# Projections and merge gates as three products of rounded parts, with a share of the remainders written by GpSimd

## The chip, the cores and the metric

The program runs on one core of one Trainium2 chip. Its time is the device time of one execution in microseconds (us). Everything is 32-bit; the changed kernel also uses the rounded 32-bit type fp32r as an operand of matrix products.

## The reference

Two transformer blocks run one after the other on the same 256 tokens of width 2048. What the change touches lies in the first block and in the vectors that modulate the second. Cut to that:

```python
def first_block(x, ...):
    hn = rms_norm(h, ln_gain[l])
    z = split_columns(hn @ w_in[l] + b_in[l])
    y_a = rglru_branch(z['lru_x'], ...) * jax.nn.silu(z['lru_gate'])
    q_b = rms_norm(split_heads(z['nsa_q'], NSA_HEADS), nsa_q_gain[l])
    ...
    y_b = nsa_branch(q_b, k_c, v_c, k_s, v_s, k_w, v_w, g_b) * jax.nn.silu(z['nsa_gate'])
    y_c = fox_branch(rms_norm(...fox_q), rms_norm(...fox_k), ...fox_v, log_f) * jax.nn.silu(z['fox_gate'])
    mg = jax.nn.sigmoid(z['merge']).reshape(b, s, N_BRANCH, D_MODEL)
    merged = (mg[:, :, 0] * (y_a @ w_branch[l, 0]) + mg[:, :, 1] * (y_b @ w_branch[l, 1])
              + mg[:, :, 2] * (y_c @ w_branch[l, 2]))
    h = h + merged @ w_out[l]
    ...
def second_block(x, c, ctx, c_ctx, w_mod, b_mod, ...):
    mod = (silu(c) @ w_mod[i] + b_mod[i])
    mod_c = silu(c_ctx) @ w_mod[i] + b_mod[i]
    sh1, sc1, g1, sh2, sc2, g2 = split(mod, 6)          # of mod_c the first two are used
    h, hc = modulate(x, norm1_w[i], sh1, sc1), modulate(ctx, norm1_w[i], shc1, scc1)
    y = token_mixer(h, hc, ...)                         # latent attention and a delta net
    x = x + g1 * y
    x = x + g2 * peer_ffn(modulate(x, norm2_w[i], sh2, sc2), ...)   # retrieved experts
    return rmsnorm(x, final_norm_w)
```

## The kernel before

Activations lie with features on the partitions: `hn` is 16 pieces of 128 features by 256 tokens. All weights stream through `ring`, four slots (`SLOTS`) of 3072 words per partition. SyncE (SP) issues every load, in an order fixed in the code, from one queue: an instruction that waits there holds all that stand behind it.

**Stage z** (from 49 to 584 us). The 77 column blocks of the first projections are each one weight block of 128x2048 (1 MB) in the first 2048 columns of slot b % 4. TensorE (PE) multiplies it by `hn` in 16 plain 32-bit matmuls of 256 columns (`gemm_block`, L272) into bank b % 4, and ScalarE (ACT) moves the bank to `z` (`evacuate`, L653). Beside it VectorE (DVE) works on 77 of the 96 chunks of `w_mod` for the second block (`modulation`, L676): for each chunk two scalar_tensor_tensor over 128x2048, one per conditioning vector, each with a sum along the row. These chunks, 1 MB each, lie in the third 1024 columns of the slots, two at a time (`mod_slots`). SP's order is z(0), mod(0), z(1), mod(1), and so on (L2917, then `load_mod`, L665). z(b) waits until block b-4 is multiplied; mod(k) waits until chunk k-2 is used (`mod_used`).

**The window** (from 584 to about 1066 us). The branches follow: a linear recurrence (LRU) of 8 rounds and its tail, the root-mean-square norms of queries and keys (QK, 7 rounds), turns and compression, then 8 heads of block-sparse attention (NSA) and 8 heads of forgetting attention (FOX). Between the branches' small products PE works off the 48 blocks of the merge gates, 16 matmuls each over `hn` (`gate_units`, L745), and ACT keeps each (`keep_gate`, L771). Gates 0 to 8 stand in the LRU rounds, 9 and 10 in the tail, 11 to 17 in QK, 18 to 20 in turns and compression, 21 to 30 in NSA, 31 to 38 in FOX, and 39 to 47 stand alone at the end. Their weights come through the same ring.

In each LRU round DVE makes the next round's convolution (L786, L789) and this round's decay (L796 to L805). In QK ACT takes the root (L892) and DVE the reciprocal (L912) and the scaling (L916). In each NSA or FOX head DVE masks the scores, takes maxima and weights, and multiplies the output into the gate (`y`, L1163 and L1270).

Of the kernel before, what the change touches and what calls it, by code (L numbers as in the profile page):

```python
# [7 lines left out]
F32 = mybir.dt.float32  # L8
# [61 lines left out]

GATES_FIRST, GATES_TAIL, GATES_QK, GATES_TURN, GATES_CMP, GATES_NSA, GATES_FOX, GATES_REST = 0, 9, 11, 18, 19, 21, 31, 39
# [25 lines left out]
class Steps:  # L97


    def __init__(self, sem, names):  # L100
        self.sem, self.names = sem, names
        assert len(set(names)) == len(names), names

    def at(self, name, it=0):
        return it * len(self.names) + (self.names.index(name) + 1)


class Stage:
# [11 lines left out]
    def finished(self, eng):  # L120

        for s in self.steps.values():
            eng.wait_ge(s.sem, self.rounds * len(s.names))


class Do:
# [60 lines left out]
def build(nc: bass.Bass, a: dict):  # L187
    with ExitStack() as ctx:
# [7 lines left out]
        ring = ctx.enter_context(nc.sbuf_tensor("ring", [P, SLOTS, SLOTW], F32))  # L196
# [5 lines left out]
        x = sb("x", D * T // P)  # L202
# [60 lines left out]
        gates_kept = new_sem("merge_gates_kept")  # L263

# [14 lines left out]
        def stage(name, rounds, **names):  # L279
            S[name] = Stage(new_sem, name, rounds, **names)  # L280
            return S[name]


        def norm_stage(name, rounds, chunks, extra_act=""):
            return stage(name, rounds, act="squares root", pe="sums", dve="inverse " + " ".join(
                f"scaled{c}" for c in range(chunks)))
# [53 lines left out]
        def softplus_act(do, t1):  # L340
# [4 lines left out]
        HN, ZAT = 0, 4096  # L345
        TMP = ZAT + N_Z * T
# [14 lines left out]
        root = cut(TMP + 4096 + DC * T, T)  # L361
# [15 lines left out]
        st_qk = stage("qk", N_QK // 4, act="root", pe="sums0 sums1", dve="inverse " + " ".join(f"scaled{c}" for c in range(4)))  # L377
# [42 lines left out]
            act="q " + " ".join(f"e{b}{t}" for b, t in BR) + " et0 et1 ctk",  # L420
# [13 lines left out]
        st_fox = stage("fox", BC, act="q v e0 e1 etk", pe="s c turned o",  # L434
# [19 lines left out]
        st_e = norm_stage("norm_e", 1, DC)  # L454
# [25 lines left out]
        st_gain = stage("gain", 1, dve=f"mod0_0 mod0_1 first half_g1 cond_silu mod{N_Z}_0 mod{N_Z}_1 second", act="cond_tanh")  # L480
        st_n2 = [norm_stage(f"norm2_{s}", 1, DC) for s in range(2)]
# [3 lines left out]
        st_cq = norm_stage("norm_cq", 1, 4)  # L485
        st_ckv = norm_stage("norm_ckv", 1, 2)
# [103 lines left out]
        st_np = norm_stage("norm_p", 1, DC)  # L590
# [40 lines left out]
        st_nf = norm_stage("norm_f", 1, DC)  # L631
# [35 lines left out]
        def modulation(dve, first, last, silu, junk):  # L667

            def chunk(k, u, landings):
                dve.wait_ge(mod_landed[u], landings * 16)  # L670
                if not (isinstance(k, int) and k == 0):

                    dve.wait_ge(mod_used, k)
                for c in range(2):
                    half_of = lambda v: v[:, c, :].rearrange("p (b n) -> p b n", b=2)
                    done = nc.vector.scalar_tensor_tensor(out=half_of(junk), in0=mod_slots[u], scalar=1.0, in1=half_of(silu),  # L676
                                                          op0=ALU.mult, op1=ALU.mult, accum_out=modv[:, k, c:c + 1])
                done.then_inc(mod_used, 1)
            k = first
            if k % 2:  # L680
                chunk(k, 1, k // 2 + 1)
                k += 1
            for u in range(2):
                chunk(k + u, u, k // 2 + 1)
            pairs_ = (last - k) // 2
            with dve.Fori(k // 2 + 1, k // 2 + pairs_) as i:
                for u in range(2):
                    chunk(i * 2 + u, u, i + 1)
            if (last - k) % 2:
                chunk(last - 1, 0, (last - 1) // 2 + 1)  # L690
            dve.wait_ge(mod_used, last)

        def mod_biased(do, first, last):

            for c in range(2):
                v = modv[:, first:last, c]
                do(f"mod{first}_{c}", nc.vector.scalar_tensor_tensor(out=v, in0=v, scalar=0.5, in1=par("b_mod", first, last - first), op0=ALU.mult, op1=ALU.add))
# [21 lines left out]

        def n1_act(act):  # L720
            barrier(act, "pre")
            norm_act(act, st_n1, 0, xc, sq, root, bank(4, 0, T), T, 1.0 / D)
            evacuate(act, "z", lambda i: z[:, i, :], lambda i: par("b_in", i))

        def n1_pe(pe):
            norm_pe(pe, st_n1, 0, sq, bank(4, 0, T), DC)
            barrier(pe, "norm_x")
            gemm(pe, "z", DC, lambda k: hn[:, k, :])

        def n1_dve(dve):  # L730
            norm_dve(dve, st_n1, 0, lambda c: xc[:, c, :], lambda c: hn[:, c, :], root, lambda c: par("ln_gain", c), DC)
            modulation(dve, 0, N_Z, silu1, junk1)


        def gate_units(pe, first, count):

            for n in range(first, first + count):
                i, k = divmod(n, DC)
                slot = window_at["mg", i] % SLOTS
                if k == 0:  # L740
                    pe.wait_ge(landed[slot], (window_at["mg", i] // SLOTS + 1) * 16)
                    if i >= 2:

                        pe.wait_ge(gates_kept, i - 1)
                last = nc.tensor.matmul(bank(2 + i % 2, 0, T), ring[:, slot, k * P:(k + 1) * P], hn[:, k, :], start=(k == 0), stop=(k == DC - 1))  # L745
# [22 lines left out]
        def keep_gate(act, i):  # L768

            act.wait_ge(weights_used, window_at["mg", i] + 1)  # L770
            nc.scalar.activation(gate_homes[i], bank(2 + i % 2, 0, T), ACT.Tanh, bias=half("b_merge", i), scale=0.5).then_inc(gates_kept, 1)  # L771

        def lru_dve(dve):
# [34 lines left out]

            conv(0)
            for c in range(BC):  # L810
# [7 lines left out]
            do("drive", nc.vector.scalar_tensor_tensor(out=zu, in0=lru_m, scalar=0.5, in1=zu, op0=ALU.mult, op1=ALU.mult))  # L818
            do.own()
# [7 lines left out]
            do.end()  # L827

        def lru_act(act):
            do = Do(act, st_lam, "act")  # L830
            softplus_act(do, lt1)

            keep_gate(act, 0)
# [40 lines left out]
        def qk_act(act):  # L874
# [9 lines left out]
            for it in range(n):  # L884
# [7 lines left out]
                do("root", nc.scalar.activation(qk_root[:, it % 2, :], ps[:, b:b + 2, :].rearrange("p b n -> p (b n)"), ACT.Sqrt, bias=par("eps"), scale=1.0 / P))  # L892
# [15 lines left out]
        def qk_dve(dve):  # L908
            for it in range(N_QK // 4):
                do, r = Do(dve, st_qk, "dve", it), qk_root[:, it % 2, :]  # L910
                do.wait("act", "root")
                do("inverse", nc.vector.reciprocal(r, r))  # L912
                do.own()
# [4 lines left out]
                do.end()  # L918

# [48 lines left out]
        def cmp_dve(dve):  # L968
            barrier(dve, "turn")

            def kv(it):
# [3 lines left out]
                for h in range(2):  # L975
                    for g in range(2):
# [11 lines left out]
            rounds(dve, 2, kv)  # L988
            do = Do(dve, st_cmp2, "dve")
# [4 lines left out]
            do.end()  # L994

# [134 lines left out]
        def nsa_dve(dve):  # L1130
            barrier(dve, "cmp2", "gates1")

            def head(h, g):
# [30 lines left out]
                do.end()  # L1164
            for g in range(2):
# [1992 lines left out]
```

## Time and profile before

| | |
|---|---|
| Median of 3 runs | 5012.19 us (lowest 5006.86) |
| Profiled execution | 5008.28 us, of it 5006.4 us of span |
| PE busy | 4576.1 us (91%) |
| DVE busy | 2506.5 us (50%) |
| ACT busy | 1424.7 us (28%) |
| GpSimd (POOL) busy | 0.2 us, 4 instructions |

The busy time is that of the engine's own instructions; PE's matmuls are pipelined. "The chain that ended last" gives 63% of the span to PE, 15% of it to L272, the line of all blocks of projections. Stage z is 535 us of the span and the window some 480 us; what comes after (the output projection, the gate, the second block with its experts) is not changed but for a reload of `x`, shorter work on the last 19 chunks of `w_mod`, and the semaphores that norms count on.

### The profile page before, as it was taken

The page shows a single profiled execution, that of the slowest core. Times are in us where ns is not written, and L with a number is a line of the kernel's source. Part 1 is how long each engine was busy: PE and PEld are TensorE (multiplying, and loading weights), DVE is VectorE, ACT ScalarE, POOL GpSimd, SP SyncE. Part 2 cuts the span into 40 slices and gives each one's busy share as a digit, 9 for nine tenths or more (in the row PEclk, how much of TensorE's full clock was granted, in tenths as well). Part 3 has the DMA queues.
Part 4 walks back from the last instruction along what each step waited for, and adds up shares of the span by engine and source line. Part 5 has one row for each costly group of instructions (what it writes and reads, how often), then busy time and mean ns, then how long its engine had stood idle before and what let it go on. Part 6 is the DMA issues. An engine that isn't in the chain of part 4 may idle for free.

```text
span 5006.4 us, 57535 instructions
## 1 busy us (share of the span) xinstructions
PE 4576.1 (91%) x22736; PEld 3778.7 (75%) x22736; DVE 2506.5 (50%) x4265; ACT 1424.7 (28%) x2544; POOL 0.2 (0%) x4
## 2 busy tenths in 40 slices
PE   6999989999985999998999998909799999999997
PEld 5888877888873458667887887809688888888886
DVE  5666572301013324345776111089566666666665
ACT  1000142200002001234443100117455555555553
POOL 0000000000000000000000000000000000000000
PEclk9999999999997999998999999959899999999999
DMA  7888533245323434120000353302554455554552
GB/s 274 306 305 304 214 130 135 101 135 167 135 101 151 151 116 144 68 87 8 1 1 1 139 164 126 128 7 105 210 199 192 187 212 214 202 200 187 197 214 84
DMA packets 135081, 751.61 MB, mean 150 GB/s; under 512 B 12256, under 2 KB 29792, under 8 KB 66144
## 3 DMA queue, kind: packets, MB, share of 16 engines
q1 hardware_dynamic: 134880, 748.79, 40.6%
q8 instruction: 144, 2.36, 0.2%
q14 instruction: 57, 0.47, 0.0%
HBM read 729.86 MB, written 18.87 MB: 150 GB/s over the span
## 4 chain that ended last, share of the span: by engine, by line
PE 63%; DVE 6%; ACT 2%; issue 1%; DMA 1%; DVEq 0%; SPq 0%; ACTq 0%
PE ps L272 15%; PE ps L2665 14%; PE ps L2641 10%; PE ps L2643 5%; PE ps L759 4%; PE ps L2349 2%; PE ps L2580 1%; PE ps L2179 1%; PE ps L2182 1%; PE ps L2572 1%; PE ps L2170 1%; PE ps L299 1%; PE ps L2228 1%; DVE area L309 1%; PE ps L2227 0%
## 5 line engine op out<-in xcount | busy, mean ns | idle before, releaser
L272 PE MATMUL ps<-area,ring 128*128 128x256 f32 (+1 forms) x5280 | 1283.4, 406 | 50.0 <-ACT area L1413 22.1
L272 PEld LDWEIGHTS ps<-area,ring 128*128 128x128 f32 x5280 | 1006.1, 191 | 327.3 <-issue 201.9
L2641 PE MATMUL ps<-hp_parts,pieces 128*128 128x512 f32 x2048 | 728.7, 400 | 33.3 <-DVE pieces L2737 33.3
L2665 PE MATMUL ps<-pieces,gact_parts 128*128 128x512 f32 x3072 | 706.2, 391 | 5.3 <-issue 2.8
L2665 PEld LDWEIGHTS ps<-pieces,gact_parts 128*128 128x128 f32 x3072 | 576.3, 188 | 127.0 <-DVE pieces L2737 3.7
L676 DVE SCALAR_TENSOR_TENSOR area<-ring,area 128x2048 f32<-128x2048 f32 x192 | 432.4, 2289 | 315.0 <-DMA ring<-w_mod_dram 314.7
L2643 PE MATMUL ps<-hp_parts,pieces 128*128 128x256 f32 x2048 | 576.8, 282 | 0.0
L2737 DVE TENSOR_TENSOR pieces<-ring,pieces 128x512 fp32r<-128x512 f32 x512 | 353.4, 691 | 308.9 <-ACT pieces L2682 308.9
L2641 PEld LDWEIGHTS ps<-hp_parts,pieces 128*128 128x128 f32 x2048 | 386.8, 189 | 129.7 <-issue 25.7
L2682 ACT ACTIVATE pieces<-ring 128x512 fp32r<-128x512 f32 x512 | 323.1, 632 | 400.0 <-PE ps L2643 312.8
L2737 DVE TENSOR_TENSOR pieces<-area,pieces 128x512 fp32r<-128x512 f32 x512 | 352.5, 689 | 162.2 <-ACT pieces L2682 153.5
L2682 ACT ACTIVATE pieces<-area 128x512 fp32r<-128x512 f32 x512 | 322.1, 630 | 312.7 <-PE ps L2665 201.2
L2643 PEld LDWEIGHTS ps<-hp_parts,pieces 128*128 128x128 f32 x2048 | 388.9, 190 | 1.2
L745 PE MATMUL ps<-area,ring 128*128 128x256 f32 x1536 | 341.7, 380 | 0.6 <-ACT area L653 0.6
L745 PEld LDWEIGHTS ps<-area,ring 128*128 128x128 f32 x1536 | 289.6, 190 | 43.0 <-issue 4.3
L759 PE MATMUL ps<-area,ring 128*128 128x256 f32 x1024 | 231.5, 385 | 0.0
L759 PEld LDWEIGHTS ps<-area,ring 128*128 128x128 f32 x1024 | 196.1, 193 | 33.2 <-issue 6.9
L653 ACT ACTIVATE area<-ps,params 128x256 f32 (+1 forms) x77 | 36.5, 474 | 506.5 <-PE ps L272 506.5
L2762 DVE TENSOR_TENSOR area<-area,ps 128x512 f32<-128x512 f32 x256 | 164.5, 684 | 3.9 <-PE ps L2665 3.6
L1289 PE MATMUL ps<-area,ring 128*128 128x256 f32 x768 | 165.9, 379 | 0.0
L1289 PEld LDWEIGHTS ps<-area,ring 128*128 128x128 f32 x768 | 145.9, 190 | 19.8
L299 PE MATMUL ps<-area,consts 128*128 128x256 f32 (+1 forms) x204 | 61.7, 472 | 90.6 <-ACT area L290 90.6
(410 smaller groups left out, 4218.0 us busy)
## 6 DMA issues: line engine op xcount, KB each, us to landing
ring<-u_dram SPq DMA_DIRECT2D x128, 1024.0 KB, 7.0
area<-v_dram SPq DMA_DIRECT2D x128, 1024.0 KB, 8.5
ring<-w_mod_dram SPq DMA_DIRECT2D x96, 1024.0 KB, 7.0
ring<-w_mg_dram SPq DMA_DIRECT2D x80, 1024.0 KB, 4.8
ring<-w_z_dram SPq DMA_DIRECT2D x77, 1024.0 KB, 4.9
ring<-w_branch_dram SPq DMA_DIRECT2D x80, 512.0 KB, 3.5
ring<-w_out_dram SPq DMA_DIRECT2D x32, 1024.0 KB, 4.8
ring<-w_y_dram SPq DMA_DIRECT2D x20, 1024.0 KB, 4.8
```

Of the source, the lines that this page charges most:

```text
L272: last = nc.tensor.matmul(bank(slot, 0, n) if out is None else out, ring[:, slot, k * P:(k + 1) * P], rhs(k), start=(k == 0), stop=(k == k ...
L299: last = nc.tensor.matmul(sums, ones, squares[:, c, :], start=(c == 0), stop=(c == chunks - 1))
L676: done = nc.vector.scalar_tensor_tensor(out=half_of(junk), in0=mod_slots[u], scalar=1.0, in1=half_of(silu), op0=ALU.mult, op1=ALU.mult, ac ...
L745: last = nc.tensor.matmul(bank(2 + i % 2, 0, T), ring[:, slot, k * P:(k + 1) * P], hn[:, k, :], start=(k == 0), stop=(k == DC - 1))
L759: last = nc.tensor.matmul(bank(6 + i % 2, 0, T), ring[:, slot, k * P:(k + 1) * P], hcat[:, 0, k, :], start=(k == 0), stop=(k == DC - 1))
L1289: last = nc.tensor.matmul(bank(4 + u % 4, 0, T), ring[:, slot, k * P:(k + 1) * P], z[:, y + k, :], start=(k == 0), stop=(k == BC - 1))
L2641: both = nc.tensor.matmul(bank(s).rearrange("p (a t) -> p a t", t=T), piece[:, b, 0, k * P:(k + 1) * P], hp2[:, :, c, :], start=(c == 0), ...
L2643: last = nc.tensor.matmul(bank(s, 0, T), piece[:, b, 1, k * P:(k + 1) * P], hp2[:, 0, c, :], start=False, stop=(c == DC - 1))
L2665: last = nc.tensor.matmul(out, gact[:, k, ga, s, t * P:(t + 1) * P], piece[:, b, va, :], start=(s == 0 and w == 0), stop=(s == GROUP - 1 a ...
L2682: nc.scalar.activation(piece[:, n % NPIECES, 0, :], source, ACT.Copy).then_inc(rounded, 1)
L2737: nc.vector.tensor_tensor(piece[:, b, 1, :], source, piece[:, b, 0, :].bitcast(F32), ALU.subtract).then_inc(remainders, 1)
L2762: last = nc.vector.tensor_tensor(y, y, bank(4 + 2 * (dc % 2) + t), ALU.add)
```

## The change

Both kinds of block, the 77 of z and the 48 gates, are multiplied as three products. ACT copies the weights to fp32r in two halves of 128x1024 (`round_z` L754, `round_gate` L836); the remainder, weight minus rounded weight, is written over the weight as fp32r. In z DVE writes the remainder of the first half (`split_z`, L759) and GpSimd that of the second (`n1_pool`, L764, 77 instructions); for the gates DVE writes both (`split_gate`, L842). `hn` is rounded by ACT (four pieces, L775) and its remainder taken by DVE (four pieces, L812) once. PE then adds rounded by rounded, rounded by remainder and remainder by rounded: 48 fp32r matmuls of 256 columns for each block in place of 16 plain ones (`three_products`, L787 to L789). The rounded `hn` takes the place of `x`, which is loaded again before the output projection.

Of `w_mod`, the chunks whose second conditioning vector the block doesn't use get one scalar_tensor_tensor in place of two: of the 77 in stage z, every second one up to chunk 62, 32 in all, gets two. The first writes its junk to banks 4 to 7, the second to the chunk itself. In QK the root is a logarithm and an exponential on ACT and DVE's reciprocal goes. Copies of queries and values on ACT go in NSA and FOX.

```diff
+        def round_z(act, b):
+            act.wait_ge(landed[b % SLOTS], (b // SLOTS + 1) * 16)
+            if b >= SLOTS:
+                act.wait_ge(weights_used, b - SLOTS + 1)
+            for q in range(2):
+                nc.scalar.activation(z_rounded[(2 * b + q) % 8], raw_piece(b, q), ACT.Copy).then_inc(weights_rounded, 1)
+
+        def split_z(dve, b):
+            dve.wait_ge(weights_rounded, 2 * b + 1)
+            nc.vector.tensor_tensor(rest_piece(b, 0), raw_piece(b, 0), z_rounded[2 * b % 8].bitcast(F32), ALU.subtract).then_inc(weights_split, 1)
+
+        def n1_pool(pool):
+            for b in range(N_Z):
+                pool.wait_ge(weights_rounded, 2 * b + 2)
+                nc.gpsimd.tensor_tensor(rest_piece(b, 1), raw_piece(b, 1), z_rounded[(2 * b + 1) % 8].bitcast(F32), ALU.subtract).then_inc(second_half_split, 1)
+
+        Z_AHEAD = 3
 
         def n1_act(act):
...
-            evacuate(act, "z", lambda i: z[:, i, :], lambda i: par("b_in", i))
...
+            for b in range(N_Z):
+                act.wait_ge(weights_used, b + 1)
+                nc.scalar.activation(z[:, b, :], bank(b % SLOTS, 0, T), ACT.Identity, bias=par("b_in", b)).then_inc(evacuated, 1)
+                if b + Z_AHEAD < N_Z:
+                    round_z(act, b + Z_AHEAD)
...
         def n1_dve(dve):
             norm_dve(dve, st_n1, 0, lambda c: xc[:, c, :], lambda c: hn[:, c, :], root, lambda c: par("ln_gain", c), DC)
-            modulation(dve, 0, N_Z, silu1, junk1)
-
+            split_z(dve, 0)
...
+            for b in range(1, Z_AHEAD):
+                split_z(dve, b)
+            for b in range(N_Z):
+                mod_chunk(dve, b, silu1)
+                if b + Z_AHEAD < N_Z:
+                    split_z(dve, b + Z_AHEAD)
...
             for c in range(BC):
                 if c + 1 < BC:
                     conv(c + 1)
                 chunk(c)
+                split_gate(dve, c + 2)
...
                 do("y", nc.vector.tensor_tensor(y, y, bank(4, 0, T), ALU.mult))
                 do.end()
+                for i in range(PER_NSA * h // DC, PER_NSA * (h + 1) // DC):
+                    split_gate(dve, GATES_NSA + i + 2)
...
                 y = z[:, h + Z_FG, :]
                 do("y", nc.vector.tensor_tensor(y, y, bank(5, 0, T), ALU.mult))
                 do.end()
+                split_gate(dve, GATES_FOX + h + 2)
```

How the order on the engines moves is shown at three places. First DVE, from the last piece of `hn` on, before (L309 is the norm's scaling, L676 the work on a chunk of `w_mod`):

```order
L309 SCALAR_TENSOR_TENSOR area<-x,params,area 128x256 x15
L676 SCALAR_TENSOR_TENSOR area,mod<-ring,area 128x2048 [waits mod_landed_0]
L676 SCALAR_TENSOR_TENSOR area,mod<-ring,area 128x2048
L676 SCALAR_TENSOR_TENSOR area,mod<-ring,area 128x2048 [waits mod_used,mod_landed_1]
L676 SCALAR_TENSOR_TENSOR area,mod<-ring,area 128x2048
```

The same place after (L759 is `split_z`, L812 the remainder of `hn`, L707 and L710 the two halves of the work on a chunk):

```order
L337 SCALAR_TENSOR_TENSOR area<-x,params,area 128x256 x15
L759 TENSOR_TENSOR ring_rounded<-ring,z_rounded 128x1024 [waits weights_rounded]
L812 TENSOR_TENSOR hn_rest<-area,x_rounded 128x1024 [waits hn_split_act_steps] x4
L759 TENSOR_TENSOR ring_rounded<-ring,z_rounded 128x1024 [waits weights_rounded] x2
L707 SCALAR_TENSOR_TENSOR ps,mod<-ring,area 128x2048 [waits mod_landed_0]
L710 SCALAR_TENSOR_TENSOR ring,mod<-ring,area 128x2x1024
L759 TENSOR_TENSOR ring_rounded<-ring,z_rounded 128x1024 [waits weights_rounded]
L707 SCALAR_TENSOR_TENSOR ps,mod<-ring,area 128x2048 [waits mod_used,mod_landed_1]
L759 TENSOR_TENSOR ring_rounded<-ring,z_rounded 128x1024 [waits weights_rounded]
L707 SCALAR_TENSOR_TENSOR ps,mod<-ring,area 128x2048 [waits mod_used,mod_landed_0]
```

Seven instructions now stand ahead of the first chunk, and between chunk b and chunk b+1 DVE takes the remainder of block b+3, which waits until ACT has rounded it.

Second SP's queue at the start of z, after (the lines L3051 and L697 are L2917 and L665 of before; the sequence is the same in both):

```order
L3051 DMA ring<-w_z_dram 128x2048
L697 DMA ring<-w_mod_dram 128x2x1024
L3051 DMA ring<-w_z_dram 128x2048
L697 DMA ring<-w_mod_dram 128x2x1024
L3051 DMA ring<-w_z_dram 128x2048
L697 DMA ring<-w_mod_dram 128x2x1024 [waits mod_used]
L3051 DMA ring<-w_z_dram 128x2048
L697 DMA ring<-w_mod_dram 128x2x1024 [waits mod_used]
```

Nothing moved here: the load of block 3 stands behind the load of chunk 2, which waits for chunk 0 on DVE.

Third DVE between two heads of NSA, after (L1289 is `y`, L1263 the masking of the next head's scores; before, the row of L842 is not there and the others stand in the same order):

```order
L1286 TENSOR_SCALAR area<-area 128x15
L1289 TENSOR_TENSOR area<-area,ps 128x256
L842 TENSOR_TENSOR ring_rounded<-ring,ring_rounded 128x1024 x2
L1263 SCALAR_TENSOR_TENSOR area<-ps,consts 128x384 x2
L1266 SCALAR_TENSOR_TENSOR area<-ps,consts 128x2x15
```

The two halves of a gate's remainder are taken between a head's output and the next head's scores.

## Rows read from the trace of the kernel before

**Rows 1.** Windows: us; busy (count) per engine; PE clock, DMA share, GB/s.
```profile
49.00:584.00 535.00, 533.99 (x2464) 469.46 (x2464) 347.92 (x311) 36.50 (x77) 0.00 (x0) 1.00 0.80 296
...
62.00:66.00 4.00, 4.00 (x21) 3.51 (x20) 1.96 (x3) 0.47 (x1) 0.00 (x0) 1.00 1.03 411
```

**Rows 2.** SP's waits, 0 to 600: line, waited for, total us, times, longest.
```profile
SPq L2917 <- PE ps L272: 382.2, 72, 5.8
SPq L665 <- DVE area L676: 71.0, 13, 44.9
```

**Rows 3.** Timeline, first chunk: start us, us, engine, line, operation, [idle before <-releaser].
```profile
49.14 2.28 DVE L676 SCALAR_TENSOR_TENSOR area<-ring,area 128x2048 f32<-128x2048 f32 x1
51.35 2.29 DVE L676 SCALAR_TENSOR_TENSOR area<-ring,area 128x2048 f32<-128x2048 f32 x1
53.57 0.08 DVE L676 DVE_READ_ACCUMULATOR area<-ring,area 128x1 f32 x1
53.68 0.55 SPq L665 DMA_DIRECT2D ring<-w_mod_dram  x1
54.27 0.60 SPq L2917 DMA_DIRECT2D ring<-w_z_dram  x1
...
59.12 2.29 DVE L676 SCALAR_TENSOR_TENSOR area<-ring,area 128x2048 f32<-128x2048 f32 x1 [0.85 <-DMA ring<-w_mod_dram]
```

**Rows 4.** DMA issues, 53.5 to 55: size, last number us to landing.
```profile
ring<-w_mod_dram SPq DMA_DIRECT2D x1, 1024.0 KB, 5.2
ring<-w_z_dram SPq DMA_DIRECT2D x1, 1024.0 KB, 7.1
```

**Rows 5.** Groups of ACT, 600 to 760: count | busy us, mean ns | idle before.
```profile
L880 ACT ACTIVATE area<-area 128x1024 f32<-128x1024 f32 x7 | 7.2, 1047 | 3.7 <-DVE area L1187 3.7
...
L892 ACT ACT_TABLE_LOAD x7 | 9.0, 1283 | 0.1
...
L892 ACT ACTIVATE area<-ps,params 128x1024 f32<-128x1024 f32 x7 | 7.8, 1114 | 1.8 <-PE ps L904 1.7
```

**Rows 6.** Groups of DVE by form: a subtraction of rounded parts in the experts.
```profile
L2752 DVE TENSOR_TENSOR gact_parts<-ring,gact_parts 128x1024 fp32r<-128x1024 f32 x32 | 39.0, 1218 | 1.1 <-ACT gact_parts L2704 1.1
```

**Rows 7.** Timeline of PE, products of rounded parts in the experts.
```profile
3700.35 0.28 PE L2643 MATMUL ps<-hp_parts,pieces 128*128 128x256 f32 x1
3700.47 0.40 PE L2641 MATMUL ps<-hp_parts,pieces 128*128 128x512 f32 x1
```

**Rows 8.** Timeline of DVE, LRU's first two rounds.
```profile
592.62 0.35 DVE L796 TENSOR_SCALAR area<-area 128x256 f32<-128x256 f32 x1 [0.43 <-ACT area L840]
...
597.12 1.52 DVE L789 SCALAR_TENSOR_TENSOR area<-area,params 128x255 f32<-128x255 f32 x3
...
600.39 0.35 DVE L796 TENSOR_SCALAR area<-area 128x256 f32<-128x256 f32 x1 [1.75 <-ACT area L840]
```

**Rows 9.** Timeline of QK: two gates kept, and a reciprocal.
```profile
699.92 0.47 ACT L771 ACTIVATE area<-ps,halves 128x256 f32<-128x256 f32 x1 [3.48 <-PE ps L745]
...
703.80 6.55 DVE L912 RECIPROCAL area<-area 128x1024 f32<-128x1024 f32 x1 [0.36 <-ACT area L892]
...
708.55 0.47 ACT L771 ACTIVATE area<-ps,halves 128x256 f32<-128x256 f32 x1 [3.48 <-PE ps L745]
```

**Rows 10.** Timeline of DVE in NSA, from one head's `y` to the next's.
```profile
866.93 0.42 DVE L1163 TENSOR_TENSOR area<-area,ps 128x256 f32<-128x256 f32 x1 [5.28 <-PE ps L1124]
868.79 1.02 DVE L1137 SCALAR_TENSOR_TENSOR area<-ps,consts 128x384 f32<-128x384 f32 x2 [1.44 <-PE ps L1105]
...
880.96 0.42 DVE L1163 TENSOR_TENSOR area<-area,ps 128x256 f32<-128x256 f32 x1 [5.28 <-PE ps L1124]
```

**Rows 11.** Timeline of DVE in FOX, the same.
```profile
994.07 0.42 DVE L1270 TENSOR_TENSOR area<-area,ps 128x256 f32<-128x256 f32 x1 [4.44 <-PE ps L1237]
...
996.23 0.74 DVE L1253 SCALAR_TENSOR_TENSOR area<-ps,area,consts 128x128 f32<-128x128 f32 x2 [1.35 <-PE ps L1227]
...
1004.14 0.42 DVE L1270 TENSOR_TENSOR area<-area,ps 128x256 f32<-128x256 f32 x1 [4.45 <-PE ps L1237]
```

More of the change, by code:

```diff
@@ L665, in load_mod, with mod_chunk @@
             sp.dma_start(mod_slots[u % 2], a["w_mod"][k].rearrange("p (b n) -> p b n", b=2)).then_inc(mod_landed[u % 2], 16)
[L667 to L691, printed above, removed]
+        def mod_chunk(dve, n, silu):
+            k, slot = MOD_ORDER[n], mod_slots[n % 2]
+            half_of = lambda v: v.rearrange("p (b n) -> p b n", b=2)
+            dve.wait_ge(mod_landed[n % 2], (n // 2 + 1) * 16)
+            if n:
+                dve.wait_ge(mod_used, n)
+            done = nc.vector.scalar_tensor_tensor(out=mod_junk, in0=slot, scalar=1.0, in1=half_of(silu[:, 0, :]),
+                                                  op0=ALU.mult, op1=ALU.mult, accum_out=modv[:, k, 0:1])
+            if k < 2 * DC:
+                done = nc.vector.scalar_tensor_tensor(out=slot, in0=slot, scalar=1.0, in1=half_of(silu[:, 1, :]),
+                                                      op0=ALU.mult, op1=ALU.mult, accum_out=modv[:, k, 1:2])
+            done.then_inc(mod_used, 1)
         def mod_biased(do, first, last):
-            for c in range(2):
+            for c in range(2 if first == 0 else 1):
+                last = last if c == 0 else 2 * DC
                 v = modv[:, first:last, c]
@@ new lines, in n1_act, with three_products @@
+            for b in range(N_Z):
[3 more added lines that the diff above has]
+                    round_z(act, b + Z_AHEAD)
+        def three_products(pe, out, rounded, rest, k, first, last):
+            nc.tensor.matmul(out, rounded, hn_rounded[:, k, :], start=first, stop=False)
+            nc.tensor.matmul(out, rounded, hn_rest[:, k, :], start=False, stop=False)
+            return nc.tensor.matmul(out, rest, hn_rounded[:, k, :], start=False, stop=last)
@@ L738, in gate_units @@
                 i, k = divmod(n, DC)
[L739 to L745, printed above, removed]
+                q, c = divmod(k, 8)
+                if k == 0 and i >= 2:
+                    pe.wait_ge(gates_kept, i - 1)
+                if c == 0:
+                    pe.wait_ge(weights_split, N_Z + 2 * i + q + 1)
+                last = three_products(pe, bank(2 + i % 2, 0, T), gate_rounded(2 * i + q)[:, c * P:(c + 1) * P],
+                                      rest_piece(window_at["mg", i], q)[:, c * P:(c + 1) * P], k, k == 0, k == DC - 1)
                 if k == DC - 1:
@@ L827, in lru_dve @@
             do.end()
+            for i in range(GATES_QK, GATES_QK + 2):
+                split_gate(dve, i)
         def lru_act(act):
@@ L831, in lru_act @@
             softplus_act(do, lt1)
+            for i in range(2):
+                round_gate(act, i)
             keep_gate(act, 0)
@@ L1298, in merge_dve @@
         def merge_dve(dve):
+            for i in range(GATES_REST + 2, N_GATES):
+                split_gate(dve, i)
             barrier(dve, "fox")
@@ L2924, in _ @@
             store_sp(sp)
+        @block.gpsimd
+        def _(pool):
+            n1_pool(pool)
         @block.tensor
```

175 lines of the change are left out of this document (129 added, 46 removed).

## The prediction

> **What bounds the kernel now.** I read the windows first, to see which engine fills stage z. From 49 to 584 us PE is busy 533.99 of 535 us with 2464 matmul records at full clock [rows 1]: 77 blocks at 534/77 = 6.94 us. DVE has 347.92 us of work there and ACT 36.50, so neither sets the pace. Next SP's waits: it stands mostly for PE to free a slot (382.2 us in 72 waits), but 13 waits, 71.0 us in all and 44.9 the longest, are for DVE to free a chunk of `w_mod` [rows 2]. The timeline of the first chunk shows what such a wait holds up [rows 3]: DVE ends chunk 0 at 53.65, SP issues the load of chunk 2 at 53.68 and only then, at 54.27, the load of block 3, whose slot had been free from the start. The reader is to see that SP's one queue ties z's loads to DVE's chunks. Before, this costs little, for PE waits for DVE nowhere in z.
>
> **The change in stage z.** In the new order DVE takes the remainder of block b+3 between chunk b and chunk b+1, and SP's order is as before. That closes a ring of waits in each block: chunk b ends; SP issues the load of chunk b+2, then that of block b+3; it lands; ACT rounds its first half; DVE subtracts; only then chunk b+1 can start. No part overlaps with another, for every one waits for the one before it. Priced from rows:
>
> - End of chunk to the issue of z: 54.27 - 53.65 = 0.62 us [rows 3].
> - Issue to landing: 7.1 us, with the 1 MB of the chunk beside it [rows 4], as it will be each time.
> - From a landing to the engine that waits: the chunk issued at 53.68 lands 5.2 later, at 58.88, and DVE starts at 59.12 [rows 3, 4], so 0.24.
> - Rounding 128x1024 on ACT: 1.05 [rows 5], from a copy-like activation of that shape.
> - Subtraction 128x1024 to fp32r on DVE: 1.22 [rows 6], and 0.05 for each of two hand-overs.
>
> This is 10.33 us. To it comes the next chunk: one scalar_tensor_tensor, 2.30, or two, 53.65 - 49.14 = 4.51 [rows 3]. The period is 12.63 or 14.84 us, against 6.94 now. From the end of chunk 0 to that of chunk 73 there are 31 double and 42 single chunks: 31 x 14.84 + 42 x 12.63 = 990.5. Chunk 0 ends 7 x 1.22 = 8.5 later than now, as three remainders of blocks and four of `hn` stand ahead of it: 62.2. Chunk 73 ends at 1052.7, the last remainder is ready 10.33 later, at 1063.0, and PE needs one block more.
>
> A block on PE: an fp32r matmul of 256 columns takes 3700.47 - 3700.35 = 0.12 us from start to start [rows 7]; with 0.117, inside the rounding of that row, 48 take 5.62. The bounds are half a plain matmul's pass, 6.94/64 = 0.108, and 0.126; none matters in z, for a block at half clock, 11.2, is still shorter than the shortest period. z ends at about 1069. Then chunks 74 to 76 and, behind the load of chunk 76, the first gate's weights: the first decay in LRU (592.62 now, [rows 8]) starts at about 1087.7. **Stage z: +495.1 us.**
>
> GpSimd's subtraction stands off this ring: only PE waits for it, and PE has 12.6 us a block. I cost it at nothing beside DVE and ACT. If that cover is gone, see the first rival. The saved reading of `w_mod` (45 scalar_tensor_tensor fewer, 2.29 us each) is inside the periods above.
>
> **The change in the window.** Each gate takes 6.94 - 5.62 = 1.3 us less on PE but 2 x 1.05 more on ACT and 2 x 1.22 = 2.44 more on DVE, so what counts is which engine sets each branch.
>
> - LRU: DVE's chain from the decay at 592.62 to the end of the convolution at 597.12 + 1.52 is 6.02; with 2.44 it is 8.46 against a period of 7.77 (592.62 to 600.39) [rows 8]. Seven rounds give +4.8; the last, which makes no convolution, gives 1.3 back: +3.5.
> - LRU's tail: three more remainders on the chain of DVE, 7.3, less 1.3 of PE for a gate: +6.0.
> - QK: now 8.62 a round (699.92 to 708.55) with the last reciprocal of 6.55 as a tail [rows 9]. After, ACT sets it: a square 1.05, two table loads 2.57, logarithm 1.11, exponential 1.05, two roundings 2.10, a kept gate 0.47 [rows 5, 9] are 8.35. Seven rounds give -1.9; of the tail 6.55 goes, and exponential and its table load, 2.33, come in: -4.2. Together -6.
> - Turns and compression: three gates, PE sets them: -3.9.
> - NSA: from `y` at 866.93 the next scores are masked at 868.79, after 1.44 idle; two subtractions in between put that at about 869.6 [rows 10]: +0.8 for each of 8 heads of 14.03. Two heads carry a second gate: 2.44 more each. +11.3.
> - FOX: 2.44 more, of which the idle 1.35 before the masking takes in most [rows 11]; I take +1.2 for each of 8 heads of 10.07: +10.
> - The last nine gates alone on PE: 9 x 1.3 = -11.6.
>
> Sum of the window: **+9.3 us**; bounds -30, if DVE's and ACT's additions all find idle time (the gates' 48 x 1.3 less what stays), and +50, if 2.44 falls whole on the chain in 20 places.
>
> Edits costed at nothing: `x` loaded again (2 MB, 14 us or more of branch blocks cover it, else +5 at most), fewer scalar_tensor_tensor later on (DVE isn't the bound there; nothing to -20), norm semaphores shared, unrolled loops.
>
> **Sum.** 495.1 + 9.3 = 504.4; on the profiled execution's 5008.28 us that is 5513; the median of the runs lies 3.9 above that execution, so I put the forecast at **5515 us**, 10% slower. It is the ring that I am unsure of by size: half a microsecond of the landing time is 73 x 0.5 = 36 us. Its own range is 5465 to 5560.
>
> **The rivals.**
>
> 1. *GpSimd and DVE can't run beside each other.* Then GpSimd's subtraction, released 1.05 after DVE's, gets in between remainder and chunk, and adds its length to each period: 74 x 1.22 = 90 us if it is as long as DVE's [rows 6]; 74 x 2.29 = 169 if it is as long as a DVE operation over as many elements as it reads one after the other, 2 x 1024 [rows 3]. 5605 to 5685. Nothing in the trace of before speaks for or against it: GpSimd does no tensor work in it. It costs only if GpSimd gets in first: its half is rounded 1.05 after DVE's, and DVE's subtraction takes 1.22 [rows 5, 6], which leaves it 0.17 us; if the chunk is first, GpSimd works in DVE's wait for the next landing, and nothing is lost. That is why it stands behind the forecast. The Trainium skill, "SBUF — State Buffer", section "Who interferes with whom", says that DVE and GpSimd share a pair of ports under an exclusive lock. "GPSIMD Engine Reference", section "Performance versus the Vector engine", lists 4497 ns for GpSimd's subtraction-like operation over 2048 elements; half of it, 2.25 us, is an estimate for this one, and by it the time would be 5515 + 74 x 2.25 = 5680. No run here shows it yet. Chance 0.36.
> 2. *The other side: z's loads don't stand behind the chunks.* If SP passes on z(b+3) while mod(b+2) waits, the ring is open and PE sets z: 77 x 5.62 = 433 instead of 534, -101; the first products start some 14 later (rounding, seven subtractions); with +9.3 in the window 5008 - 101 + 14 + 9 = 4930, 1.6% faster. The transfers would want 2.1 MB in 5.62 us, 373 GB/s; 411 were reached for 4 us [rows 1]. It decides at the point where SP issues z(b+3) before chunk b's end. Against it: 53.65, 53.68, 54.27 in that order [rows 3], and the 13 waits [rows 2]. Chance 0.04.
> 3. *The change doesn't do what it says:* three products are no cheaper in time than two passes each, so that a matmul of 256 fp32r columns costs as much as one plain pass, 0.217. Then a block is 10.4 us, still inside the period in z, but 48 gates cost 3.5 more each: +166, 5680. Against it stand the 0.12 us [rows 7]. Chance 0.05.
>
> **How the numbers follow.** The ring as priced, 0.55: 5515. The range 5465 to 5705 holds the ring with its bounds, the first rival with both ends and the third; outside are the second rival and a ring that is off by more than a microsecond, some 0.17 together. A measurement of this kernel can tell about 2%, 100 us, from no change. Only the second rival and a ring that is mostly open somewhere lie within 2% or better: faster 0.01, same 0.04, slower 0.95.
>
> **What would show it.** In the changed kernel SP's waits for DVE at the load of a chunk (L697) come once for each block; DVE waits at L759 for ACT, and ACT for the landing, some 8 us in each period; the periods alternate 12.6 and 14.8 up to chunk 62 and are 12.6 after it; PE is busy about 430 of 1020 us in z, and its granted clock may fall in the gaps without effect. If the scalar_tensor_tensor or the subtraction of DVE are longer than 2.29 and 1.22 while GpSimd works, the first rival is right. LRU rounds of 8.5, heads of 14.8 and 11.3 would bear out the window. The forecast is wrong if two loads of 1 MB land much sooner than 7.1 us, or if SP's queue doesn't hold z behind a chunk.

## The result, and the profile after

The changed kernel takes 5687.25 us (median of 4 runs, 5685.68 to 5688.98) against 5009.73 before; the ratio is 1.1355, interval 1.1332 to 1.1377. One of the four runs before took 12268 us; that slow run stands outside the ratio. The changed kernel is 13.5% slower, inside the range and at the upper end of the first rival (5605 to 5685), not at the likeliest case (5515). Its profiled execution has a span of 5683.7 us, 677.3 longer than before.

The windows of the changed kernel, with the columns of [rows 1]: stage z, then LRU's rounds, NSA, FOX and the last nine gates.

```profile
58.00:1215.00 1157.00, 602.27 (x3691) 589.25 (x3689) 495.32 (x291) 175.77 (x225) 191.19 (x76) 0.72 0.36 135
1239.00:1309.00 70.00, 47.64 (x324) 45.21 (x323) 49.45 (x75) 28.34 (x53) 0.00 (x0) 0.84 0.40 145
...
1486.00:1596.00 110.00, 93.72 (x674) 87.59 (x672) 50.05 (x136) 44.95 (x132) 0.00 (x0) 0.94 0.24 82
1612.00:1696.00 84.00, 64.09 (x477) 60.79 (x477) 41.14 (x93) 27.63 (x58) 0.00 (x0) 0.94 0.27 90
1696.00:1750.00 54.00, 54.00 (x445) 53.51 (x445) 19.08 (x17) 18.27 (x24) 0.00 (x0) 1.00 0.45 154
```

Where PE filled stage z before, it is now busy 602 of 1157 us at a granted clock of 0.72, and the transfers run at 135 instead of 296 GB/s. No engine is full, as must be where the work waits in a ring. SP's waits show who holds the loads (compare [rows 2], where PE did):

```profile
SPq L697 <- DVE ps L707: 572.1, 43, 13.6
SPq L697 <- DVE ring L710: 528.6, 32, 55.5
```

SP stands 1101 of 1215 us at the load of a chunk, 75 times, and never for PE to free a slot of z. One pass of the ring, from one remainder to the next, in the timeline of DVE, GpSimd, ACT and SP (the rows of four engines in order of time, PE's left out):

```profile
387.12 1.22 DVE L759 TENSOR_TENSOR ring_rounded<-ring,z_rounded 128x1024 fp32r<-128x1024 f32 x1 [9.20 <-ACT z_rounded L754]
...
388.11 2.46 POOL L764 TENSOR_TENSOR ring_rounded<-ring,z_rounded 128x1024 fp32r<-128x1024 f32 x1 [14.55 <-ACT z_rounded L754]
388.26 4.46 DVE L707 SCALAR_TENSOR_TENSOR ps<-ring,area 128x2048 f32<-128x2048 f32 x1
...
392.64 0.14 DVE L707 DVE_READ_ACCUMULATOR ps<-ring,area 128x1 f32 x1
392.81 0.55 SPq L697 DMA_DIRECT2D ring<-w_mod_dram  x1
...
393.89 0.34 SPq L3051 DMA_DIRECT2D ring<-w_z_dram  x1
...
400.41 2.00 ACT L754 ACTIVATE z_rounded<-ring 128x1024 fp32r<-128x1024 f32 x2 [12.02 <-DMA ring<-w_z_dram]
401.50 1.23 DVE L759 TENSOR_TENSOR ring_rounded<-ring,z_rounded 128x1024 fp32r<-128x1024 f32 x1 [8.72 <-ACT z_rounded L754]
```

The chunk ends at 392.78, its successor's load is issued at 392.81 and z's only at 393.89; the block lands 6.5 us later (the group below), ACT rounds, and DVE, which had waited 8.72 us, subtracts at 401.50. This period is 14.38 us. From chunk 0 to chunk 73 the periods with one operation have a mean of 14.58, those with two 16.76. The landing in this pass (over all passes z's loads have a median of 7.0):

```profile
ring<-w_mod_dram SPq DMA_DIRECT2D x1, 1024.0 KB, 5.1
ring<-w_z_dram SPq DMA_DIRECT2D x1, 1024.0 KB, 6.5
```

The second thing to see is the 4.46. The chunk's first operation, 2.29 us long in [rows 3], began 0.15 us after GpSimd's and ended 2.15 after it. The groups of DVE in the changed kernel, 0 to 1300 us, each form apart:

```profile
L707 DVE SCALAR_TENSOR_TENSOR ps<-ring,area 128x2048 f32<-128x2048 f32 x77 | 337.1, 4378 | 3.2 <-DMA ring<-w_mod_dram 3.1
L759 DVE TENSOR_TENSOR ring_rounded<-ring,z_rounded 128x1024 fp32r<-128x1024 f32 x77 | 94.2, 1225 | 660.3 <-ACT z_rounded L754 660.3
L710 DVE SCALAR_TENSOR_TENSOR ring<-ring,area 128x2048 f32<-128x2048 f32 x32 | 75.2, 2350 | 0.0
```

L707, which comes next to GpSimd's instruction, takes 4378 ns in the mean; L710, the same operation right behind it, 2350; before, both took 2289.

### The profile page after: what moved, and what is told of

Its sections match the earlier page's. It is cut to its first block, busy times and chain, and to the rows that moved or that the text cites. A ratio compares the mean times of both kernels' runs of the same rounds, so it can differ in the third digit from the quotient of the medians.

```text
span 5683.7 us, 61390 instructions
## 1 busy us (share of the span) xinstructions
PE 4612.5 (81%) x24736; PEld 3903.4 (69%) x24736; DVE 2690.1 (47%) x4306; ACT 1664.1 (29%) x2781; POOL 198.4 (3%) x81
## 4 chain that ended last, share of the span: by engine, by line
PE 55%; DVE 5%; ACT 2%; issue 1%; DMA 1%; DVEq 0%; SPq 0%; ACTq 0%
PE ps L300 13%; PE ps L2795 12%; PE ps L2771 9%; PE ps L2773 4%; PE ps L869 4%; PE ps L2479 2%; PE ps L2309 1%; PE ps L2312 1%; PE ps L2710 1%; PE ps L2702 1%; PE ps L2300 1%; PE ps L327 1%; PE ps L2358 1%; DVE area L337 0%; PE ps L2357 0%
## 5 line engine op out<-in xcount | busy, mean ns | idle before, releaser
L787 PE MATMUL ps<-x_rounded,z_rounded 128*128 128x256 f32 x1232 | 426.3, 346 | 571.4 <-ACT area L781 554.7
L300 PE MATMUL ps<-area,ring 128*128 128x256 f32 (+1 forms) x2816 | 749.4, 429 | 41.0 <-ACT area L1541 22.1
L300 PEld LDWEIGHTS ps<-area,ring 128*128 128x128 f32 x2816 | 536.6, 191 | 253.8 <-issue 192.5
L787 PEld LDWEIGHTS ps<-x_rounded,z_rounded 128*128 128x128 f32 x1232 | 307.3, 249 | 584.6 <-ACT area L781 567.5
L789 PE MATMUL ps<-x_rounded,ring_rounded 128*128 128x256 f32 x2000 | 634.1, 317 | 0.0
L707 DVE SCALAR_TENSOR_TENSOR ps<-ring,area 128x2048 f32<-128x2048 f32 x96 | 380.8, 3967 | 185.6 <-DMA ring<-w_mod_dram 185.4
L789 PEld LDWEIGHTS ps<-x_rounded,ring_rounded 128*128 128x128 f32 x2000 | 458.6, 229 | 0.0
L754 ACT ACTIVATE z_rounded<-ring 128x1024 fp32r<-128x1024 f32 x154 | 154.1, 1048 | 967.0 <-DMA ring<-w_z_dram 967.0
L788 PE MATMUL ps<-hn_rest,z_rounded 128*128 128x256 f32 x1232 | 414.3, 336 | 0.0
L759 DVE TENSOR_TENSOR ring_rounded<-ring,z_rounded 128x1024 fp32r<-128x1024 f32 x77 | 94.2, 1225 | 660.3 <-ACT z_rounded L754 660.3
L788 PEld LDWEIGHTS ps<-hn_rest,z_rounded 128*128 128x128 f32 x1232 | 306.6, 249 | 0.0
L787 PE MATMUL ps<-x_rounded,ring_rounded 128*128 128x256 f32 x768 | 233.1, 303 | 34.9 <-DVE ring_rounded L842 34.9
```

The costliest lines, as they stand in the source:

```text
L300: last = nc.tensor.matmul(bank(slot, 0, n) if out is None else out, ring[:, slot, k * P:(k + 1) * P], rhs(k), start=(k == 0), stop=(k == k ...
L707: done = nc.vector.scalar_tensor_tensor(out=mod_junk, in0=slot, scalar=1.0, in1=half_of(silu[:, 0, :]), op0=ALU.mult, op1=ALU.mult, accum_ ...
L754: nc.scalar.activation(z_rounded[(2 * b + q) % 8], raw_piece(b, q), ACT.Copy).then_inc(weights_rounded, 1)
L787: nc.tensor.matmul(out, rounded, hn_rounded[:, k, :], start=first, stop=False)
L788: nc.tensor.matmul(out, rounded, hn_rest[:, k, :], start=False, stop=False)
L789: return nc.tensor.matmul(out, rest, hn_rounded[:, k, :], start=False, stop=last)
```

## The experiments

Two theories were to be told from their rivals. The ring: z's loads wait in SP's queue behind a chunk that waits for the block before. The exclusion: GpSimd's subtraction and DVE's operations on two operands in SBUF don't run beside each other. All kernels start from the changed one. The edits are shown shortened, some in words.

**Loads one block ahead.**

```diff
+  # load_z(b): wait until block b - 4 is multiplied, then issue the load of block b
+  for b in range(Z_LEAD):                 # Z_LEAD = 1
+      load_z(b)
+  for b in range(count):
+      if b + Z_LEAD < count:
+          load_z(b + Z_LEAD)
+      load_mod(sp, b, b)
```

> The changed kernel, with one edit: SP issues the load of block b+1 of z ahead of the load of chunk b, so that z's loads run one block further ahead of the chunks. Theory (ring through SP's queue): one pass of the ring now spans two chunks, so the period falls from 14.6 and 16.8 us to DVE's own work (subtraction 1.22 and chunk 4.46 or 6.8) or half the ring, 7 to 8.5 us; stage z falls from 1157 us to 520 to 650 and the whole to 5050 to 5180. Rival (the landing or the transfer rate sets the period, whatever SP's order): the period stays over 12 us and the whole over 5500.

5155 us, 1.0296 of before (1.0266 to 1.0326). Nothing else was changed and 532 us went: the ring is most of the loss. Stage z ended at 685 instead of 1215. GpSimd still costs:

```profile
L707 DVE SCALAR_TENSOR_TENSOR ps<-ring,area 128x2048 f32<-128x2048 f32 x77 | 273.0, 3545 | 3.2 <-DMA ring<-w_mod_dram 3.0
L759 DVE TENSOR_TENSOR ring_rounded<-ring,z_rounded 128x1024 fp32r<-128x1024 f32 x77 | 160.1, 2081 | 130.4 <-ACT z_rounded L754 130.4
```

Here, too, the mean of the subtraction rises, to 2081 ns: where the order of the two engines shifts, another instruction is held.

**Both halves on DVE.**

```diff
   def split_z(dve, b):
-      dve.wait_ge(weights_rounded, 2 * b + 1)
-      nc.vector.tensor_tensor(rest_piece(b, 0), raw_piece(b, 0), ...)
+      for q in range(2):
+          dve.wait_ge(weights_rounded, 2 * b + q + 1)
+          nc.vector.tensor_tensor(rest_piece(b, q), raw_piece(b, q), ...)
-  n1_pool(pool)
```

> The changed kernel, but DVE writes both halves of the remainder in z and GpSimd does nothing. Theory (GpSimd and the chunk's scalar_tensor_tensor exclude each other): the first operation of a chunk falls from 4.46 to 2.29 us, the second subtraction adds 1.17, so the periods fall by 1.0 to 13.6 and 15.7, 74 of them 74 us: about 5610. Rival (the chunk is slow because it writes to PSUM beside PE, or for another reason than GpSimd): it stays at 4.46, and the period rises by 1.2: about 5775.

5611 us (1.1207, 1.1174 to 1.1239): more work on DVE, in a ring in which every microsecond of DVE counts, and 76 us less. The groups of this kernel:

```profile
L760 DVE TENSOR_TENSOR ring_rounded<-ring,z_rounded 128x1024 fp32r<-128x1024 f32 x154 | 181.7, 1222 | 663.7 <-ACT z_rounded L754 663.7
L707 DVE SCALAR_TENSOR_TENSOR ps<-ring,area 128x2048 f32<-128x2048 f32 x77 | 176.6, 2293 | 3.0 <-DMA ring<-w_mod_dram 2.9
```

The operation that writes to PSUM is back at 2293 ns, so the write to PSUM is not what stretched it.

**GpSimd later.**

```diff
   pool.wait_ge(weights_rounded, 2 * b + 2)
+  if b >= 3:
+      pool.wait_ge(mod_used, b - 1)
```

> The changed kernel, with one added wait: GpSimd takes the remainder of block b only when chunk b-2 is done, that is, in the time in which DVE waits for the next landing. Its work is the same, moved by some 3 us. Theory (exclusion): the chunk's first operation takes 2.29, the periods fall by 2.17 to 12.4 and 14.6, in all 160 us: about 5525. Rival (the stretch has another cause, or GpSimd's work costs something wherever it stands): no change, 5687.

5527 us (1.104, 1.1008 to 1.1072), 160 less, with GpSimd's 77 instructions all still there. The timelines of GpSimd and of DVE, one pass:

```profile
390.74 2.35 POOL L766 TENSOR_TENSOR ring_rounded<-ring,z_rounded 128x1024 fp32r<-128x1024 f32 x1 [12.11 <-DVE ring L710]
```

```profile
386.10 2.29 DVE L707 SCALAR_TENSOR_TENSOR ps<-ring,area 128x2048 f32<-128x2048 f32 x1
388.31 0.14 DVE L707 DVE_READ_ACCUMULATOR ps<-ring,area 128x1 f32 x1
388.31 2.28 DVE L710 SCALAR_TENSOR_TENSOR ring<-ring,area 128x2048 f32<-128x2048 f32 x1
...
399.43 1.23 DVE L759 TENSOR_TENSOR ring_rounded<-ring,z_rounded 128x1024 fp32r<-128x1024 f32 x1 [8.83 <-ACT z_rounded L754]
```

In DVE's wait GpSimd's work costs nothing; beside DVE's work its 2.46 us cost 2.17. That is exclusion, not a common slowing: GpSimd's instruction itself takes 2.35 here and 2.46 beside DVE. This kernel is also the likeliest case of the prediction, made real: 5527 against 5515. Two misses partly cancel in it: LRU's first decay is 6 us sooner than priced (1081.3, not 1087.7), and the window is 20 longer.

**Ring open and GpSimd out.** The first experiment with `Z_LEAD = 2`, and the second's edit.

> Both at once: SP issues z's loads two blocks ahead of the chunks, and DVE writes both halves of the remainder. Theory (ring and exclusion are the whole loss in z): DVE sets the pace with 2.44 + 2.29 or 4.58 us, in the mean 5.9 a block, z takes about 460 us against 535 in the kernel before; with the window's loss of some 33 us and a longer start the whole is 4970 to 5010. Rival (the transfers, 2.1 MB a block, or ACT set it): 6.5 to 8 us a block, 5040 to 5150.

4969 us (0.9924, 0.9895 to 0.9953): faster than before. The window of stage z:

```profile
58.00:500.00 442.00, 436.86 (x3688) 435.28 (x3686) 415.29 (x367) 178.29 (x226) 0.00 (x0) 1.00 0.94 354
```

PE is busy 437 of 442 us at the full granted clock, 5.7 us a block: three products do pay, 535 us become 442. I had DVE as the limit at 5.9; it is at 415 of 442, and the transfers at 94% of their engines' time. So the two mechanisms together are the whole loss in z, and the bound moves back to PE.

**Ring open and GpSimd in.** The changed kernel with SP's order alone edited, `Z_LEAD = 2`.

> The changed kernel with GpSimd's remainders as they are, and SP's order alone edited: z's loads two blocks ahead of the chunks (the ring is open, as in the run at 4968 us that had both halves on DVE). Theory (GpSimd's 2.46 us exclude DVE's subtraction and chunk): DVE and GpSimd share one interface, 1.22 + 2.46 + 2.29 or 4.58 us, in the mean 6.9 a block, 533 us for z: about 5040. Rival (GpSimd's work is a help once nothing waits on the ring: DVE has 4.5 us a block, PE sets it at 5.6): 4950.

5020 us (1.0024, 1.0015 to 1.0034), between the two expectations and nearer to the exclusion: 51 us slower than with GpSimd out. Stage z ended at 551 instead of 500. Its groups of DVE:

```profile
L707 DVE SCALAR_TENSOR_TENSOR ps<-ring,area 128x2048 f32<-128x2048 f32 x77 | 237.6, 3085 | 11.0 <-DMA ring<-w_mod_dram 10.9
L759 DVE TENSOR_TENSOR ring_rounded<-ring,z_rounded 128x1024 fp32r<-128x1024 f32 x77 | 153.3, 1992 | 3.0 <-ACT z_rounded L754 2.9
L710 DVE SCALAR_TENSOR_TENSOR ring<-ring,area 128x2048 f32<-128x2048 f32 x32 | 108.0, 3375 | 0.0
```

All three are longer in the mean than in the run with both halves on DVE (2293, 1222, 2286): (3085 - 2293) x 77 + (1992 - 1222) x 77 + (3375 - 2286) x 32 = 155 us, 2.0 us for each of GpSimd's 77 instructions. DVE is now the fullest engine of stage z, busy 482 of 493 us:

```profile
58.00:551.00 493.00, 447.97 (x3691) 442.67 (x3689) 481.56 (x291) 176.87 (x225) 242.25 (x76) 0.99 0.83 314
```

To spare DVE a subtraction of 1.2, GpSimd takes 2.0 from it: its help is a loss even with the ring open.

**Plain gates in the window.** The kernel of 4969 us, but the 48 gates as single 32-bit products.

```diff
+  for q in range(4):                      # once, after z: hn = rounded part + remainder
+      nc.vector.tensor_tensor(hn[:, v, :], hn_rest..., hn_rounded..., ALU.add)
-  round_gate(...), split_gate(...), three_products(...)
+  nc.tensor.matmul(bank(2 + i % 2, 0, T), ring[:, slot, k * P:(k + 1) * P], hn[:, k, :], ...)
```

> The run with z's loads two blocks ahead and both remainders on DVE (4968 us), but the 48 merge gates are plain 32-bit products as before: no rounding and no remainder in the window; DVE first adds the two parts of hn together again (four additions of 1.22 us). Theory (the rounded gates lose about 33 us in LRU, NSA and FOX and win 11 in the last nine): the LRU round goes back to 7.8, heads to 14.0 and 10.1, and the whole to 4968 - 33 + 5 = about 4940. Rival (the window's loss comes from the other edits in it, QK's exponential or the copies that went): the rounds stay and the whole is 4968 or, without the 1.3 us gained for a gate, above it.

4920 us (0.9824, 0.9808 to 0.9841), 20 better than I expected. From the first decay of LRU to the first product of the merge it takes 470.5 us (512.5 to 983.0), against 509.5 with rounded gates (521.1 to 1030.6): the rounded gates lose 39 there, after their gain of 11 in the last nine; the start of LRU comes 9 sooner as well.

**Rounding and remainder moved.** The kernel of 4969 us, rounded gates.

```diff
   # LRU, ACT
-  keep_gate(c + 1), round_gate(c + 3), then the next round's activations
+  the round's four activations, round_gate(c + 2), keep_gate(c + 1)
   # FOX, DVE
-  y(h), split_gate(h + 2), r0 and r1 of head h + 1
+  weights of head h, split_gate(h + 1), y(h)
```

> The same run (4968 us) with rounded gates, but in LRU ACT rounds the next gate after the round's four activations instead of ahead of them, and in FOX DVE takes the remainder after the weights of the next head, where it idles 4.4 us, instead of between a head's output and the next head's scores. Theory (rounding and remainder stand on the path of the branch because of their place): LRU's round falls from 9.8 to 8.5 or less (-9 us), FOX's head from 11.9 to 10.1 to 10.6 (-10 to -14), the whole to about 4945. Rival (the gate's weights come too late, with two slots between landing and use): LRU's rounds stay near 9.7, and only FOX gains.

4924 us (0.9831, 0.9815 to 0.9848). In the mean LRU's round went from 9.63 to 8.03 us and FOX's head from 12.1 to 8.64, below the 10.07 of before and the 9.74 of the plain gates. Why LRU gained: in the changed kernel ACT, in order, waited at the rounding for the gate's weights, and the round's own activations stood behind it. The waits of ACT in LRU in the changed kernel, 1239 to 1309 us, then those of DVE:

```profile
ACT ring_rounded L836 <- DMA ring<-w_mg_dram: 21.4, 6, 5.4
```

```profile
DVE area L909 <- ACT area L961: 20.9, 4, 8.4
```

With the rounding behind the activations DVE's wait is 2.5 us in all. Why FOX gained, in DVE's timeline of the moved kernel (L844 is the remainder, L1399 the output `y`):

```profile
917.08 0.42 DVE L1399 TENSOR_TENSOR area<-area,ps 128x256 f32<-128x256 f32 x1 [1.07 <-PE ps L1364]
917.42 0.48 DVE L1375 TENSOR_SCALAR area<-consts,area 128x128 f32<-128x128 f32 x2
...
922.30 2.35 DVE L844 TENSOR_TENSOR ring_rounded<-ring,ring_rounded 128x1024 fp32r<-128x1024 f32 x2
925.72 0.42 DVE L1399 TENSOR_TENSOR area<-area,ps 128x256 f32<-128x256 f32 x1 [1.06 <-PE ps L1364]
```

The 2.35 us lie where DVE waited for PE, and still waits 1.06; the head is 925.72 - 917.08 = 8.64. PE is now nearly full in these heads, at full clock:

```profile
873.90:934.40 60.50, 58.75 (x471) 55.45 (x470) 39.99 (x92) 26.93 (x57) 0.00 (x0) 1.00 0.35 122
```

**All remainders moved.** The same with two more moves, in NSA and in QK.

```diff
   # NSA, DVE: where the gate isn't needed at once
-  y(h), split_gate(i + 2), scores of head h + 1
+  y(h), scores and maxima of head h + 1, split_gate(i + 2), wait for the exponentials
   # QK, DVE: one remainder fewer ahead of the first round
-  split_gate(11), split_gate(12); after round it: split_gate(13 + it)
+  split_gate(11); after round it: split_gate(12 + it)
```

> The run at 4924 us (loads two ahead, remainders on DVE, LRU's rounding and FOX's remainder moved) with two more moves: in NSA the remainder, where the gate isn't needed at once, is taken after the next head's maxima, where DVE waits 2.5 us for ACT's exponentials, and in QK one remainder fewer stands ahead of the first round. Theory (a remainder costs only where it stands on the branch's path): about 8 us in NSA and 2 in QK, 4914. Rival (PE then waits for the gate's remainder in the middle of a head, and loses the same): 4924 or more.

4915 us (0.9812, 0.9796 to 0.9828), 9 less than the last; NSA from first to last output takes 100.1 instead of 109.7. The move in QK missed: from the end of LRU's tail to QK's last scaling 75.9 us pass instead of 73.7, where 2 less were expected. This is the fastest of all, 1.9% below the kernel before, and 13.6% below the changed one; against the plain gates the 5 us are hardly more than their runs vary (4914.96 to 4924.53 there).

## Why the prediction was right, and where it wasn't

**The ring was right**, in mechanism and nearly in size. Without GpSimd I had priced the periods at 12.63 and 14.84 us; taking the stretch of 4.46 - 2.29 = 2.17 off the measured 14.58 and 16.76 leaves 12.41 and 14.59, and the kernel with GpSimd later has 12.4 and 14.6. In the pass shown the issue of z's load came later after the chunk's end than the 0.62 us of [rows 3] (1.11; the median of all passes is 0.8), the landing sooner than the 7.1 of [rows 4] (6.5; the median is 7.0), and ACT started 0.02 after the landing where I had put 0.24. That such shifts leave 0.22 us is partly luck, but 73 of them are only 16 us.

**The step that failed** is "I cost it at nothing beside DVE and ACT", for GpSimd's subtraction. I held it likelier that the chunk's instruction would be first, since GpSimd had 0.17 us to get in. It was issued 0.15 us before the chunk, in pass after pass, and the chunk waited. What took its place is the first rival, at its upper end: 2.17 us a period against the bounds of 1.22 and 2.29, (4378 - 2289) x 77 = 161 us in all, which the later GpSimd gave back as 160. The Trainium skill, "SBUF — State Buffer", section "Who interferes with whom", has whoever comes second of two such instructions wait in full for the first; the trace agrees, with 4.46 us for an operation of 2.29. The Trainium skill, "GPSIMD Engine Reference", section "Performance versus the Vector engine", led to an estimate of 2.25 us for GpSimd's instruction; measured were 2.46 beside DVE and 2.35 where it had the time to itself.

**The window was mis-sized.** I had +9.3 us; from LRU's first decay (592.6 before, 1239.4 after) to the end it was 677.3 - 646.8 = +30.5. By terms, priced and measured:

| | priced | measured |
|---|---|---|
| LRU's rounds | +3.5 | +13.8 |
| LRU's tail | +6.0 | +4.4 |
| QK | -6 | -5.1 |
| turns, compression | -3.9 | +1.4 |
| NSA | +11.3 | +11.6 |
| FOX | +10 | +18.2 |
| last nine gates | -11.6 | -11.4 |
| what follows | 0 | -2.4 |

LRU: I counted DVE's chain (8.46 a round) and left out that ACT's rounding waits in order for a transfer, ahead of the activations that DVE waits for; moved, the round was 8.03, under my sum. FOX: I let the idle 1.35 before the masking, [rows 11], take in most of the remainder's 2.44. It took in little: the masking (L1377) waits for a product of PE over what L1372 writes, and L1372 stands behind the remainder, so 1.03 of the idle time is still there:

```profile
1671.17 0.42 DVE L1394 TENSOR_TENSOR area<-area,ps 128x256 f32<-128x256 f32 x1 [3.33 <-PE ps L1361]
1671.82 2.36 DVE L842 TENSOR_TENSOR ring_rounded<-ring,ring_rounded 128x1024 fp32r<-128x1024 f32 x2 [0.22 <-ACT ring_rounded L836]
1674.09 0.48 DVE L1372 TENSOR_SCALAR area<-consts,area 128x128 f32<-128x128 f32 x2
1675.60 0.74 DVE L1377 SCALAR_TENSOR_TENSOR area<-ps,area,consts 128x128 f32<-128x128 f32 x2 [1.03 <-PE ps L1351]
...
1683.94 0.42 DVE L1394 TENSOR_TENSOR area<-area,ps 128x256 f32<-128x256 f32 x1 [4.88 <-PE ps L1361]
```

I also missed that the head itself gets shorter: 9.74 us with the copies dropped and plain gates, where PE is busy 66.5 of 68.2 us in seven heads, and 8.64 with the rounded gates, which take less of PE, and the remainder off the path. Heads of 12.8 and 11.2 us alternate here (the next `y` is at 1695.18), and their windows show why:

```profile
1671.17:1683.94 12.77, 9.93 (x69) 9.47 (x68) 5.81 (x13) 3.82 (x9) 0.00 (x0) 0.87 0.25 83
1683.94:1695.18 11.24, 8.39 (x69) 7.91 (x68) 5.81 (x13) 3.85 (x9) 0.00 (x0) 1.00 0.28 93
```

PE's work is the same, but in the long head it takes 1.54 us more at a mean granted clock of 0.87: after 2.8 us of idle time at the remainder, PE runs some 3 us at 0.50 (1.2 GHz), then at full clock again. In the short head the same idle time isn't followed by a fall; why every second one stays open. So of the 3.5 us between heads of 12.1 and 8.64, 2.6 are the remainder (11.24 - 8.64) and 0.9 the clock. What makes the 5 us between priced and measured in turns and compression is open too.

So the rival's 5685 met 5687 by luck as well as by its mechanism: the ring was 16 us shorter than priced and the stretch 9, the window 21 longer and the two ends of stage z some 8 (chunk 0 ended at 65.1 instead of 62.2; from the end of chunk 73 to LRU's first decay 42.6 us passed, where 35.0 was priced and the rival adds 2.3). **The other rivals** fell. SP never passed on a load of z; and a block on PE at full clock took 5.7 us, 48 products of 0.12, as [rows 7] said. PE's price had no part in stage z: its clock of 0.72 there, with 7.6 us of idle time ahead of a block in the mean, cost nothing, for PE waited anyway.

## What to carry to other kernels

Where one queue issues two streams of loads in turn, a wait of the one holds the other; before adding a use of the second stream's data to the engine that frees the first, follow the circle, since no single engine shows it as busy. Work given to GpSimd was free here only where DVE idled: beside DVE instructions with two operands in SBUF it took from DVE 2.0 to 2.2 us for each instruction of 2.35 to 2.46. And work that is added to an in-order engine costs by its place: with the same 2.4 us between two heads a FOX head took 12.1 us, and with them inside a head 8.64, where PE was full.

## What was not expected of the hardware

GpSimd's second instruction shows how long the exclusion can last. In the changed kernel it stood from 53.56 on:

```profile
53.56 9.35 POOL L764 TENSOR_TENSOR ring_rounded<-ring,z_rounded 128x1024 fp32r<-128x1024 f32 x1 [8.88 <-ACT z_rounded L754]
```

while DVE went on, instruction after instruction with no gap:

```profile
51.56 4.62 DVE L812 TENSOR_TENSOR hn_rest<-area,x_rounded 128x1024 fp32r<-128x1024 f32 x4
56.10 2.35 DVE L759 TENSOR_TENSOR ring_rounded<-ring,z_rounded 128x1024 fp32r<-128x1024 f32 x2
58.37 2.29 DVE L707 SCALAR_TENSOR_TENSOR ps<-ring,area 128x2048 f32<-128x2048 f32 x1
60.58 0.14 DVE L707 DVE_READ_ACCUMULATOR ps<-ring,area 128x1 f32 x1
60.58 4.48 DVE L710 SCALAR_TENSOR_TENSOR ring<-ring,area 128x2048 f32<-128x2048 f32 x1
```

It ended at 62.91 after 9.35 us, some 7 of them waiting, and the DVE operation that was held is the one behind the reading of the accumulator, at 60.58. In the steady passes GpSimd got in between DVE's subtraction and the chunk without such a reading. So an instruction that waits does not always get the next turn; what decides it between two DVE instructions these runs don't tell.
